# Weights packed by the host, constants waited for where they are first used, and one expert load moved ahead of a gather, in a hybrid encoder layer

## The chip, the cores and the metric

The kernel runs on one core of a Trainium2 chip. The metric is device time in microseconds of one execution, the median of several runs. The trace is of one execution, taken by the hardware profiler; its times are counted from the span's start. Engines are named as the profile does: PE is TensorE (PEld its weight loads), DVE is VectorE, ACT is ScalarE, POOL is GpSimd, SP is SyncE, which only issues DMAs here; a q behind a name (SPq) is the engine's sequencer.

## The reference

One encoder layer for 512 prompt tokens and 64 sample tokens that share the weights, all in float32:

```
h = x @ w_in                                   # (576, 1024) @ (1024, 5956)
A: HGRN2 gated linear recurrence, 4 heads, chunks of 64          -> y_hg  (576, 512)
B: sparse attention, 8 heads x 64, keys chosen by a light indexer -> o_att (576, 512)
merged = sigmoid(g_hg) * (y_hg @ w_br_hg) + sigmoid(g_att) * (o_att @ w_br_att)
x1 = LN1(alpha * x + merged @ w_out)
MoE: top 1 of 4 groups, then top 2 of the 4 SwiGLU experts in it (16 experts, D_EXPERT 256)
     h = silu(x1 @ w_gate[e]) * (x1 @ w_up[e]);   y += weight * (h @ w_down[e])
out = LN2(alpha * x1 + y)
```

The keys and values of the attention and the state of the recurrence are returned too.

## The kernel before

**Split products.** Each float32 product is made of three passes on TensorE: operands are split into a high part (written by ScalarE, `cut`, L1316) and a low part (value minus high part, written by VectorE, `low_part`, L1784), and high x high, low x high and high x low are accumulated.

**Projections.** `plan` orders the columns of the projections in groups of 256: 24 groups of w_in (one has 68 columns), 4 "branch" groups (rows of w_br_hg over rows of w_br_att) and 4 "out" groups of w_out. Group 0 comes with the inputs in `c_start`. Every other group is loaded by `load_group` (L615) into one of two raw slots of 128 partitions x 8 x 256 floats when the slot's last user has been split; one partition's share is 8 rows of 256 floats from 8 places of the matrix, and a branch group takes two DMAs. Units of a group (a 128 x 288 or a 128 x 256 result) go round three PSUM banks; ScalarE or VectorE copies a bank out, and TensorE takes the fourth unit when the first bank is free.

**Order.** Each engine's program is written out by hand in one order; other work (indexer, recurrence, attention) is put between units. SyncE's order at the start: the five pieces of `c_start`, groups 1 and 2, then the constants ident, (cached index keys, on their own semaphore), reset, pairs, small and normw, which all count on `s_const` (16 each, 80 in all), then the recurrence's state. ScalarE splits the opening input, then group 1, then waits `act.wait_ge(s_const, 80)` (L1529), then copies the first unit out (L1352). TensorE's index transposes and VectorE's decay wait for `s_const` on their own; of the constants, ScalarE reads only `small`, in `head_norms` (L1449).

**Experts.** 16 experts in order, each with its gathered tokens (up to 112 rows of 1,024 floats, gathered by GpSimd from x1 in DRAM, L1718). Per expert SyncE loads gate (8 rows of 256 floats a partition), up (the same) and down (2 rows of 1,024 floats); four slots take the experts in turn (`WS = 4`). ScalarE and VectorE split them (L1594, L2278, L1610, L2339), TensorE makes gate and up (L1210), transposes (L1219) and down (L1233); the weighted result is stored by a DMA from ScalarE (L1656). Expert e + 4's gate and up are loaded when expert e's gate and up product is done:

```
            expert_down(2)
            sp.wait_ge(s_x1d, 16 * (NT + 1))      # x1 is in DRAM
            sp.wait_ge(s_tx, NT)                  # its last transpose is done
            sp.wait_ge(m_g[0], 16)                # the first gather has landed
            expert_gate_up(3)
            expert_down(3)
            for e in range(WS, NX):
                sp.wait_ge(m_gu, e - WS + 1)
                expert_gate_up(e)
                if e > WS:
                    sp.wait_ge(m_y, e - WS)
                    expert_down(e - 1)
```

**End.** After expert 13's products SyncE loads x1 again (L752). When the results of the first 14 experts are stored and that load is there, GpSimd adds them to x1 by ten gathers (L1728); the last two experts are added by TensorE with one-hot matrices (L1285). VectorE, ScalarE and GpSimd make the last layer norm, SyncE stores it. A path for an overfull expert exists (`over > 0`) and isn't taken.

Of the kernel before, what the change touches and what calls it, by code (L numbers as in the profile page):

```python
# [14 lines left out]
P = 128  # L15
D = 1024
# [21 lines left out]
RAW = 2  # L38
# [131 lines left out]
LEVEL_PARTS = [(0, 1), (2, 3, 4), (5, 6)]  # L170


def encoder_layer(nc, x_prompt, x_sample, c_start, cache_k, cache_v, cache_idx_k, state_hgrn, w_in, hg_norm_w,
                  w_br_hg, w_br_att, w_out, ln1_g, ln1_b, ln2_g, ln2_b, w_rg, b_rg, w_re, b_re,
                  w_gate, w_up, w_down, c_ident, c_pairs, c_reset, c_lower, c_small, c_eoff, c_tid, c_order, c_iota, c_tidf,
                  y_prompt, y_sample, nk_p, nv_p, nik_p, ns_p, nk_s, nv_s, nik_s, ns_s):
    groups, units = plan()
    NG = len(groups)
# [19 lines left out]
    with ExitStack() as ctx:  # L198
# [374 lines left out]
        w_gate_e = w_gate[0].rearrange("g e (k p) f -> (g e) p k f", p=P)  # L573
        w_up_e = w_up[0].rearrange("g e (k p) f -> (g e) p k f", p=P)
        w_down_e = w_down[0].rearrange("g e (k p) d -> (g e) p k d", p=P)

        def dram_w(kind, col, width, slot):

            if kind == "in":
                return [(raw[:, slot, :, 0:width], w_in[0].rearrange("(k p) c -> p k c", p=P)[:, :, col:col + width])]  # L580
            if kind == "branch":
                return [(raw[:, slot, 0:4, 0:width], w_br_hg[0].rearrange("(k p) c -> p k c", p=P)[:, :, col:col + width]),
                        (raw[:, slot, 4:8, 0:width], w_br_att[0].rearrange("(k p) c -> p k c", p=P)[:, :, col:col + width])]
            return [(raw[:, slot, :, 0:width], w_out[0].rearrange("(k p) c -> p k c", p=P)[:, :, col:col + width])]

        raw_need = []
        landed = [0] * RAW
        for g, (kind, _, _) in enumerate(groups):
            landed[g % RAW] += 0 if g == 0 else 32 if kind == "branch" else 16
            raw_need.append(landed[g % RAW])  # L590

        def filled(engine, n):
# [18 lines left out]
        def _(sp):  # L611
# [3 lines left out]
            def load_group(g):  # L615
                if g > RAW:

                    sp.wait_ge(s_wh, g - RAW + 1)
                    sp.wait_ge(s_wl, g - RAW + 1)
                for dst, src in dram_w(*groups[g], g % RAW):  # L620
                    sp.dma_start(dst, src).then_inc(s_raw[g % RAW], 16)

            def load_gates(m):
                if m >= GLD:
# [16 lines left out]
            for g in range(2, NG):  # L641
                if units[opens[min(g, OUT0 - 1)]][1] == "br":
                    break
                if g > 2:
                    load_group(g)
                if g == 3:

                    emptied(sp, unit_of["ik", 0, 1])
                    sp.dma_start(ki2[64:128, :], kiw[0:64, :]).then_inc(s_kic, 16)
                    sp.wait_ge(s_itc, 2)  # L650
                    sp.dma_start(nik_p[0, 0].rearrange("(i p) c -> p i c", p=P), tok4[:, 0:4, 0:64]).then_inc(s_store, 16)
                    sp.dma_start(nik_s[0, 0], tok4[0:64, 4, 0:64]).then_inc(s_store, 16)
                if g == units[unit_of["aq", 0, 0]][0]:
                    sp.wait_ge(s_of, UNITS)
                    for h in range(HH):
                        sp.dma_start(ns_p[0, 0, h], S[:, 0, h, :]).then_inc(s_store, 16)
                        sp.dma_start(ns_s[0, 0, h], S[:, 1, h, :]).then_inc(s_store, 16)

                    sp.wait_ge(s_y, 1)
                    sp.dma_start(kc[:], cache_k[0, 0].rearrange("(j p) h d -> p j (h d)", p=P)).then_inc(s_kc, 16)  # L660
                    sp.dma_start(vc[:], cache_v[0, 0].rearrange("(j p) h d -> p j (h d)", p=P)).then_inc(s_kc, 16)
                if g == units[unit_of["av", 0, 0]][0]:
                    for i in range(NT):
                        emptied(sp, unit_of["kt", 0, i])
                        dst = nk_p[0, 0, i * P:(i + 1) * P] if i < 4 else nk_s[0, 0]
                        sp.dma_start(dst.rearrange("s h d -> s (h d)"), ktok[0:ROWS[i], i % 2, :]).then_inc(s_kst[i % 2], 16)
                if g == units[AT0][0] + 2:
                    sp.wait_ge(s_store, STORED)
                    for m in range(2):
                        sp.wait_ge(s_gst[m], 16 * 5)  # L670
                        load_gates(m)
                if g == units[AT0][0] + 1:
                    for j in range(2):
                        for i in range(NT):
                            emptied(sp, unit_of["av", j, i])
                    sp.dma_start(nv_p[0, 0].rearrange("(i p) h d -> p i (h d)", p=P), va[:, 0:4, :]).then_inc(s_sk, 16)
                    sp.dma_start(nv_s[0, 0].rearrange("s h d -> s (h d)"), va[0:64, 4, :]).then_inc(s_sk, 16)
# [31 lines left out]


            def expert_gate_up(e):
                sp.dma_start(wgu[e % WS][:, :, 0:F], w_gate_e[e]).then_inc(m_w[e % WS], 16)
                sp.dma_start(wgu[e % WS][:, :, F:2 * F], w_up_e[e]).then_inc(m_w[e % WS], 16)

            def expert_down(e):
                sp.dma_start(wd[e % WS][:], w_down_e[e]).then_inc(m_wd[e % WS], 16)

            def store_x1(i):
                sp.wait_ge(s_x1, i + 1)
# [16 lines left out]
            expert_down(2)  # L736
            sp.wait_ge(s_x1d, 16 * (NT + 1))
            sp.wait_ge(s_tx, NT)
            sp.wait_ge(m_g[0], 16)
            expert_gate_up(3)  # L740
            expert_down(3)

            for e in range(WS, NX):
# [11 lines left out]
            with sp.If(over > 0):  # L755

                sp.wait_ge(s_zero, 2)
                sp.dma_start(slot_d.rearrange("(p n) a -> p (n a)", p=P), zero[:]).then_inc(s_zd, 16)
                sp.wait_ge(s_sct, 16 * 2 * NT)

                sp.wait_ge(m_y, NX)
                sp.wait_ge(m_ys[0], 16 * EARLY // 2)
                sp.wait_ge(m_ys[1], 16 * EARLY // 2)
                with sp.Fori(0, NX) as e:
                    for k in range(1, BLOCKS):
                        n = (BLOCKS - 1) * e + k

                        sp.wait_ge(e_i, n)
                        sp.dma_start(wgu[0][:, :, 0:F], w_gate_e[e]).then_inc(e_w, 16)
                        sp.dma_start(wgu[0][:, :, F:2 * F], w_up_e[e]).then_inc(e_w, 16)  # L770
                        sp.dma_start(wd[0][:], w_down_e[e]).then_inc(e_w, 16)
# [22 lines left out]
        def _(pe):  # L794
# [465 lines left out]
            with pe.If(over > 0):  # L1260
                pe.wait_ge(s_ylo.sem, s_ylo.at(3))
                with pe.Fori(0, NX * (BLOCKS - 1)) as n:
# [4 lines left out]
                    pe.wait_ge(e_w, 64 * n + 64)  # L1267
# [35 lines left out]
        def _(act):  # L1303
# [144 lines left out]

            def head_norms():  # L1449

                act.wait_ge(s_msc, 2 * HH)
                link(act.activation(q[:, :, :], q[:, :, :], ACT.Ln, scale=1.0 / P, bias=small[:, 0:1]))
                act.activation(q[:, :, :], q[:, :, :], ACT.Exp, scale=-0.5).then_inc(s_rms, 1)
# [72 lines left out]
            for k in range(KD):  # L1526
                start_high(k)
            cut(1)
            act.wait_ge(s_const, 80)  # L1529
            exps_at = {unit_of["hi", 0, 4] + 3 * h + d: (h, d) for h in range(2) for d in range(3)}  # L1530
            for n in range(BR0):
                for what, x in events_of(n):
# [171 lines left out]
        def _(pool):  # L1704
# [27 lines left out]
            with pool.If(over > 0):  # L1732
# [12 lines left out]
                pool.memset(stx[:, 1:2], 0).then_inc(e_i, 1)  # L1745
                with pool.Fori(0, NX * (BLOCKS - 1)) as n:

                    pool.wait_ge(e_w, 64 * n + 64)
# [713 lines left out]
            "c_tidf": np.repeat((t[:, None] + P * np.arange(NT)[None, :]).astype(np.float32)[:, :, None], NX, axis=2)}  # L2462


def opening_inputs(inputs):


# [3 lines left out]
    return {"c_start": np.concatenate([x, w], axis=2)}  # L2471


_INS = ("x_prompt", "x_sample", "c_start", "cache_k", "cache_v", "cache_idx_k", "state_hgrn", "w_in", "hg_norm_w",
        "w_br_hg", "w_br_att", "w_out", "ln1_g", "ln1_b", "ln2_g", "ln2_b", "w_rg", "b_rg", "w_re", "b_re",
        "w_gate", "w_up", "w_down")
# [25 lines left out]
```

## Time and profile before

| | us |
|---|---|
| median of 3 runs | 789.95 (789.07 to 790.24) |
| the profiled execution | 792.53 |
| its span, first to last instruction | 790.7 |
| PE busy | 725.1 |
| DVE busy | 564.0 |
| ACT busy | 395.4 |
| POOL busy | 48.8 |

Busy times are added up over the span and overlap. The profiled execution's own time stands above its span; both are of one execution, and the median is of others. The DMA share is the mean busy share of the core's 16 DMA engines; it can pass 1.00 a little, since packets of one engine overlap.

### The profile page before, as it was taken

The numbers are of one execution on the slowest core, as the hardware profiler recorded it, in microseconds if no ns is written. First come the engines' busy times: TensorE is split into PE (matmuls) and PEld (weight loads), VectorE is DVE, ScalarE is ACT, GpSimd is POOL, SyncE is SP. The second block draws the span as 40 slices with busy tenths as digits, with TensorE's granted clock in tenths as the row PEclk, the third lists the DMA queues.
The fourth block names the chain that finished last, engine by engine and source line by source line (L and its number), as shares of the span: only waits on it lengthen the run. The fifth ranks groups of instructions, "written<-read, shape, count | busy, mean of one in ns | idle before, by whom it ended". The sixth has DMA issues, their size and how long they took to land.

```text
span 790.7 us, 13403 instructions
## 1 busy us (share of the span) xinstructions
PE 725.1 (92%) x5267; PEld 639.6 (81%) x5267; DVE 564.0 (71%) x1058; ACT 395.4 (50%) x663; POOL 48.8 (6%) x39
## 2 busy tenths in 40 slices
PE   8999999999999899899999899899789999998950
PEld 7979999999998899877788899887677777775630
DVE  4255966988794999767733566474889999887557
ACT  5347942559327233345555433111338888886621
POOL 0000000000000000000000000000011111000465
PEclk9999999999999999999999999999989999998975
DMA  8241132220431324134200891751669999999693
GB/s 291 81 147 55 54 100 61 70 70 4 142 118 49 127 69 153 61 104 162 69 32 31 276 342 54 204 193 45 227 184 350 381 376 365 386 356 368 176 178 119
DMA packets 94640, 131.06 MB, mean 166 GB/s; under 512 B 10704, under 2 KB 76240, under 8 KB 94576
## 3 DMA queue, kind: packets, MB, share of 16 engines
q1 hardware_dynamic: 87120, 106.98, 40.5%
q0 software_dynamic: 3360, 12.06, 6.1%
q10 hardware_dynamic: 4096, 11.14, 3.6%
q8 instruction: 43, 0.70, 0.4%
q14 instruction: 21, 0.17, 0.1%
HBM read 111.13 MB, written 18.89 MB: 164 GB/s over the span
## 4 chain that ended last, share of the span: by engine, by line
PE 64%; DVE 15%; DMA 7%; ACT 6%; issue 4%; SPq 2%; POOL 1%; ACTq 0%; DVEq 0%; POOLq 0%
PE pp L859 27%; PE pw L1210 10%; PE pp L1058 5%; PE pp L1233 4%; PE pp L839 3%; DMA wgu<-in_w_up_dram 3%; PE pw L918 2%; ACT w_hi L1316 2%; DVE w_lo L1784 2%; PE pw L1027 2%; PE pw L1007 2%; PE pp L991 2%; PE pp L1196 1%; DMA Gt<-ye_d,deste 1%; DVE stats L2099 1%
## 5 line engine op out<-in xcount | busy, mean ns | idle before, releaser
L859 PE MATMUL pp<-x_hi,w_hi 128*128 128x288 f32 (+1 forms) x600 | 186.6, 311 | 6.6 <-DVE w_lo L1784 3.2
L859 PE MATMUL pp<-x_lo,w_hi 128*128 128x288 f32 (+1 forms) x600 | 178.1, 297 | 0.0
L859 PE MATMUL pp<-x_hi,w_lo 128*128 128x288 f32 (+1 forms) x600 | 177.9, 297 | 0.0
L859 PEld LDWEIGHTS pp<-x_hi,w_hi 128*128 128x128 f32 (+1 forms) x600 | 114.2, 190 | 15.0 <-issue 9.8
L859 PEld LDWEIGHTS pp<-x_lo,w_hi 128*128 128x128 f32 (+1 forms) x600 | 113.3, 189 | 0.2
L859 PEld LDWEIGHTS pp<-x_hi,w_lo 128*128 128x128 f32 (+1 forms) x600 | 113.0, 188 | 0.0
L1784 DVE TENSOR_TENSOR w_lo<-w_raw,w_hi 128x2048 fp32r<-128x2048 f32 (+1 forms) x29 | 64.8, 2234 | 30.5 <-ACT w_hi L1316 30.3
L2278 DVE TENSOR_TENSOR glo<-wgu,ghi 128x1024 fp32r<-128x1024 f32 x64 | 76.6, 1218 | 5.9 <-ACT ghi L1594 5.7
L1594 ACT ACTIVATE ghi<-wgu 128x1024 fp32r<-128x1024 f32 x64 | 65.6, 1054 | 4.1 <-DMA wgu<-in_w_up_dram 4.1
L1718 POOL DMA_INDIRECT xg<-x_d,stok x16 | 17.5, 1094 | 690.9 <-DVE stok L2328 576.4
L1210 PE MATMUL pw<-ghi,xTh 128*112 128x512 f32 x128 | 52.5, 410 | 6.3 <-issue 6.1
L1316 ACT ACTIVATE w_hi<-w_raw 128x2048 fp32r<-128x2048 f32 (+1 forms) x29 | 54.0, 1863 | 4.5 <-ACT gring L1352 4.4
L1210 PE MATMUL pw<-glo,xTh 128*112 128x512 f32 x128 | 51.3, 401 | 0.0
L1210 PE MATMUL pw<-ghi,xTl 128*112 128x512 f32 x128 | 51.2, 400 | 0.0
L839 PE MATMUL pp<-w_hi,x_hi 128*128 128x256 f32 (+1 forms) x160 | 45.2, 282 | 0.0
L839 PE MATMUL pp<-w_lo,x_hi 128*128 128x256 f32 (+1 forms) x160 | 45.1, 282 | 0.0
L839 PE MATMUL pp<-w_hi,x_lo 128*128 128x256 f32 (+1 forms) x160 | 45.1, 282 | 0.0
L2339 DVE TENSOR_TENSOR dlo<-wd,dhi 128x1024 fp32r<-128x1024 f32 x30 | 35.4, 1221 | 11.5 <-ACT dhi L1610 11.5
L859 PE MATMUL pp<-y_hi,w_hi 128*128 128x288 f32 x128 | 38.1, 298 | 2.9 <-DVE gring L2068 2.9
L859 PE MATMUL pp<-y_hi,w_lo 128*128 128x288 f32 x128 | 37.8, 295 | 0.0
L1210 PEld LDWEIGHTS pw<-ghi,xTh 128*112 128x112 f32 x128 | 22.8, 178 | 15.6 <-issue 8.7
L1907 DVE TENSOR_REDUCE AT<-Gm 64x64 f32<-64x448 f32 x36 | 34.4, 956 | 0.9
(357 smaller groups left out, 1630.9 us busy)
## 6 DMA issues: line engine op xcount, KB each, us to landing
w_raw<-in_w_in_dram SPq DMA_DIRECT2D x22, 1024.0 KB, 5.6
wgu<-in_w_gate_dram SPq DMA_DIRECT2D x16, 1024.0 KB, 12.5
wgu<-in_w_up_dram SPq DMA_DIRECT2D x16, 1024.0 KB, 15.4
wd<-in_w_down_dram SPq DMA_DIRECT2D x16, 1024.0 KB, 15.4
ye_d<-ysb ACTq DMA_DIRECT2D x14, 448.0 KB, 6.8
gates_d<-gring ACTq DMA_DIRECT2D x16, 288.0 KB, 2.1
w_raw<-in_w_out_dram SPq DMA_DIRECT2D x4, 1024.0 KB, 7.1
start<-in_c_start_dram SPq DMA_DIRECT2D x3, 832.0 KB, 8.1
```

What stands on the lines that cost most here:

```text
L839: mm = pe.matmul(pp[0:r, b, 0:GW], lx[:, k, part * P:part * P + r], rw[:, g % 2, k, :], start=(k == 0 and y == 0), stop=(k == last and y = ...
L859: mm = pe.matmul(pp[0:wide, b, 0:HT], lw, rx, start=(k == 0 and y == 0), stop=(k == last and y == 2))
L1058: mm = pe.matmul(pp[0:r, 2 * b + j // 2, GW * (j % 2):GW * (j % 2 + wide)], lx[:, k, i * P:i * P + r], w, start=(k == 0 and y == 0), stop= ...
L1210: mm = pe.matmul(pw[0:CAP, e % 2, :], lx[:, k, :], rw[:, k, :], start=(k == 0 and y == 0), stop=(k == KD - 1 and y == 2))
L1233: mm = pe.matmul(ppf[1][0:CAP, half * 512:(half + 1) * 512], lh[:, f, :], rw[:, half * 512:(half + 1) * 512], start=(f == 0 and y == 0), s ...
L1316: act.activation(w_hi(g)[:, :, 0:width], raw[:, g % RAW, :, 0:width], ACT.Copy).then_inc(s_wh, 1)
L1594: act.activation(ghi[e % 2][:, 2 * n:2 * n + 2, :], wgu[e % WS][:, 2 * n:2 * n + 2, :], ACT.Copy).then_inc(m_gh, 1)
L1718: pool.indirect_dma_start(xg[0:CAP, j, :], None, x1_d, bass.IndirectOffsetOnAxis(ap=stok[0:CAP, e:e + 1], axis=0)).then_inc(m_g[j], 16)
L1784: dve.tensor_tensor(w_lo(g)[:, :, 0:width], raw[:, g % RAW, :, 0:width], w_hi(g)[:, :, 0:width].bitcast(F32), ALU.subtract).then_inc(s_wl, 1)
L1907: ins = dve.tensor_reduce(AT[lo:lo + HALF, u % 2, lo:lo + HALF], Gm[lo:lo + HALF].rearrange("p l t -> p t l"), AX.X, ALU.add)
L2278: dve.tensor_tensor(glo[e % WS][:, 2 * n:2 * n + 2, :], wgu[e % WS][:, 2 * n:2 * n + 2, :], ghi[e % 2][:, 2 * n:2 * n + 2, :].bitcast(F32) ...
L2339: dve.tensor_tensor(dlo[e % WS][:, f, :], wd[e % WS][:, f, :], dhi(e)[f][:].bitcast(F32), ALU.subtract).then_inc(m_dl, 1)
```

## The change

The host lays the weights out as SBUF holds them: `w_all` has one block of 128 x 8 x 256 floats for each projection group, `w_gu` one of 128 x 8 x 512 for each expert (gate next to up), `w_dn` one of 128 x 2 x 1,024. A group is one DMA (a branch group too), gate and up are one DMA, and the semaphores count accordingly. ScalarE's wait for the constants moves to `head_norms`. SyncE waits for the two loads of cached index keys before it adds a third DMA on their semaphore. The fourth expert's gate and up are issued ahead of the wait for the first gather.

```diff
-            if kind == "in":
-                return [(raw[:, slot, :, 0:width], w_in[0].rearrange("(k p) c -> p k c", p=P)[:, :, col:col + width])]
...
-                for dst, src in dram_w(*groups[g], g % RAW):
-                    sp.dma_start(dst, src).then_inc(s_raw[g % RAW], 16)
+                width = groups[g][2]
+                sp.dma_start(raw[:, g % RAW, :, 0:width], w_all[g][:, :, 0:width]).then_inc(s_raw[g % RAW], 16)
...
                     emptied(sp, unit_of["ik", 0, 1])
+                    sp.wait_ge(s_kic, 32)
                     sp.dma_start(ki2[64:128, :], kiw[0:64, :]).then_inc(s_kic, 16)
...
             def expert_gate_up(e):
-                sp.dma_start(wgu[e % WS][:, :, 0:F], w_gate_e[e]).then_inc(m_w[e % WS], 16)
-                sp.dma_start(wgu[e % WS][:, :, F:2 * F], w_up_e[e]).then_inc(m_w[e % WS], 16)
+                sp.dma_start(wgu[e % WS][:], w_gu[e]).then_inc(m_w[e % WS], 16)
 
             def expert_down(e):
-                sp.dma_start(wd[e % WS][:], w_down_e[e]).then_inc(m_wd[e % WS], 16)
+                sp.dma_start(wd[e % WS][:], w_dn[e]).then_inc(m_wd[e % WS], 16)
...
             sp.wait_ge(s_tx, NT)
+            expert_gate_up(3)
             sp.wait_ge(m_g[0], 16)
-            expert_gate_up(3)
             expert_down(3)
...
             def head_norms():
 
+                act.wait_ge(s_const, 80)
                 act.wait_ge(s_msc, 2 * HH)
...
             cut(1)
-            act.wait_ge(s_const, 80)
...
             def gate_up_high(e, n):
                 if n == 0:
-                    act.wait_ge(m_w[e % WS], 32 * (e // WS + 1))
+                    act.wait_ge(m_w[e % WS], 16 * (e // WS + 1))
...
+def laid_out(inputs):
+    groups, _ = plan()
+    rows = {"in": inputs["w_in"][0], "out": inputs["w_out"][0],
+            "branch": np.concatenate([inputs["w_br_hg"][0], inputs["w_br_att"][0]], axis=0)}
+    w_all = np.zeros((len(groups), P, KD, GW), np.float32)
+    for g, (kind, col, width) in enumerate(groups):
+        w_all[g, :, :, 0:width] = rows[kind][:, col:col + width].reshape(KD, P, width).transpose(1, 0, 2)
+    gate, up = (inputs[n][0].reshape(NX, KD, P, F).transpose(0, 2, 1, 3) for n in ("w_gate", "w_up"))
+    return {"w_all": w_all, "w_gu": np.concatenate([gate, up], axis=3),
+            "w_dn": inputs["w_down"][0].reshape(NX, 2, P, D).transpose(0, 2, 1, 3)}
```

## Rows read from the trace of the kernel before

**Rows 1.** The page: busy time of PE, DMA share by slice, packet counts.

```profile
PE 725.1 (92%) x5267; PEld 639.6 (81%) x5267; DVE 564.0 (71%) x1058; ACT 395.4 (50%) x663; POOL 48.8 (6%) x39
...
DMA  8241132220431324134200891751669999999693
...
DMA packets 94640, 131.06 MB, mean 166 GB/s; under 512 B 10704, under 2 KB 76240, under 8 KB 94576
```

**Rows 2.** The chain that ended last: start us, us, what ran or was waited for.

```profile
493.85 7.01 DMA w_raw<-in_w_out_dram
...
577.76 4.44 DMA xg<-x_d,stok
...
682.91 5.78 PE pw L1210 x24
...
698.59 20.33 DMA wgu<-in_w_up_dram
...
742.01 1.58 POOL Gt L1728
```

**Rows 3.** Timeline of ACT: start us, us, instruction [idle before, what ended it].

```profile
18.93 1.02 ACT L1352 ACTIVATE qi<-pp 128x288 f32<-128x288 f32 x3 [4.12 <-DMA normw<-in_hg_norm_w_dram]
...
718.94 2.01 ACT L1594 ACTIVATE ghi<-wgu 128x1024 fp32r<-128x1024 f32 x2 [4.09 <-DMA wgu<-in_w_up_dram]
```

**Rows 4.** Timeline of PE, at the opening, the output projection and experts 13 to 15.

```profile
19.39 0.40 PE L859 MATMUL pp<-x_hi,w_hi 128*128 128x288 f32 x1 [2.16 <-ACT qi L1352]
...
505.27 0.36 PE L1058 MATMUL pp<-wo_hi,m_hi 128*128 128x256 f32 x1 [2.43 <-DVE wo_lo L1784]
...
711.59 0.46 PE L1210 MATMUL pw<-ghi,xTh 128*112 128x512 f32 x1
...
724.96 0.74 PE L1210 MATMUL pw<-ghi,xTh 128*112 128x512 f32 x1 [1.77 <-issue]
...
736.74 0.46 PE L1210 MATMUL pw<-ghi,xTh 128*112 128x512 f32 x1
```

**Rows 5.** Windows: stretch, its length, busy us of engines, granted PE clock, DMA share, GB/s.

```profile
5.00:9.50 4.50, 4.01 (x16) 3.96 (x17) 2.33 (x5) 2.66 (x7) 0.00 (x0) 1.00 1.00 401
20.00:23.40 3.40, 3.40 (x16) 3.40 (x15) 0.00 (x0) 0.00 (x0) 0.00 (x0) 0.51 0.92 300
...
650.00:700.00 50.00, 49.35 (x243) 37.55 (x242) 44.99 (x49) 42.85 (x53) 6.00 (x6) 1.00 1.06 371
...
724.90:729.90 5.00, 4.94 (x12) 3.61 (x13) 5.00 (x6) 4.16 (x5) 0.00 (x0) 0.50 1.02 405
729.90:733.00 3.10, 3.10 (x16) 2.32 (x15) 0.93 (x1) 0.00 (x0) 0.00 (x0) 1.00 1.03 422
```

**Rows 6.** DMA from 16.45 to 16.95 us: packets by size, cumulative.

```profile
DMA packets 137, 0.18 MB, mean 362 GB/s; under 512 B 49, under 2 KB 100, under 8 KB 137
```

**Rows 7.** Timeline of SP's DMA issues: start us, time the issue took, what.

```profile
3.58 5.10 SPq L621 DMA_DIRECT2D w_raw<-in_w_in_dram  x2
8.72 3.49 SPq L630 DMA_DIRECT2D ident<-in_c_ident_dram  x1
...
565.05 0.47 SPq L720 DMA_DIRECT2D x_d<-xr  x1
...
582.28 0.37 SPq L712 DMA_DIRECT2D wgu<-in_w_gate_dram  x1
...
722.62 0.64 SPq L752 DMA_DIRECT2D Gt<-x_d  x1
```

**Rows 8.** DMA issues by line: count, KB each, median us from issue to landing.

```profile
w_raw<-in_w_in_dram SPq DMA_DIRECT2D x22, 1024.0 KB, 5.6
...
x_d<-xr SPq DMA_DIRECT2D x1, 256.0 KB, 4.7
```

**Rows 9.** The page: the queue of 16 KB instruction loads: packets, MB, share.

```profile
q8 instruction: 43, 0.70, 0.4%
```

More of the change, by code:

```diff
@@ L170, with encoder_layer @@
 LEVEL_PARTS = [(0, 1), (2, 3, 4), (5, 6)]
-def encoder_layer(nc, x_prompt, x_sample, c_start, cache_k, cache_v, cache_idx_k, state_hgrn, w_in, hg_norm_w,
-                  w_br_hg, w_br_att, w_out, ln1_g, ln1_b, ln2_g, ln2_b, w_rg, b_rg, w_re, b_re,
-                  w_gate, w_up, w_down, c_ident, c_pairs, c_reset, c_lower, c_small, c_eoff, c_tid, c_order, c_iota, c_tidf,
+def encoder_layer(nc, x_prompt, x_sample, c_start, cache_k, cache_v, cache_idx_k, state_hgrn, hg_norm_w,
+                  ln1_g, ln1_b, ln2_g, ln2_b, w_rg, b_rg, w_re, b_re,
+                  w_all, w_gu, w_dn, c_ident, c_pairs, c_reset, c_lower, c_small, c_eoff, c_tid, c_order, c_iota, c_tidf,
                   y_prompt, y_sample, nk_p, nv_p, nik_p, ns_p, nk_s, nv_s, nik_s, ns_s):
@@ L572, in encoder_layer @@
         slot_v = slot_d.rearrange("(b s e) a -> e b s a", e=NX, b=BLOCKS)
[L573 to L577, printed above, removed]
-            if kind == "in":
-                return [(raw[:, slot, :, 0:width], w_in[0].rearrange("(k p) c -> p k c", p=P)[:, :, col:col + width])]
[L581 to L584, printed above, removed]
         raw_need = []
         landed = [0] * RAW
-        for g, (kind, _, _) in enumerate(groups):
-            landed[g % RAW] += 0 if g == 0 else 32 if kind == "branch" else 16
+        for g in range(NG):
+            landed[g % RAW] += 0 if g == 0 else 16
             raw_need.append(landed[g % RAW])
@@ L768, in _ @@
                         sp.wait_ge(e_i, n)
-                        sp.dma_start(wgu[0][:, :, 0:F], w_gate_e[e]).then_inc(e_w, 16)
-                        sp.dma_start(wgu[0][:, :, F:2 * F], w_up_e[e]).then_inc(e_w, 16)
-                        sp.dma_start(wd[0][:], w_down_e[e]).then_inc(e_w, 16)
+                        sp.dma_start(wgu[0][:], w_gu[e]).then_inc(e_w, 16)
+                        sp.dma_start(wd[0][:], w_dn[e]).then_inc(e_w, 16)
                         sp.dma_start(stx[0:CAP, 0:1], slot_v[e, k], allow_slow_non_contiguous=True).then_inc(e_w, 16)
@@ L1266, in _ @@
                     mm.then_inc(m_t, 1)
-                    pe.wait_ge(e_w, 64 * n + 64)
+                    pe.wait_ge(e_w, 48 * n + 48)
                     pe.wait_ge(m_xh, NX + n + 1)
@@ L1746, in _ @@
                 with pool.Fori(0, NX * (BLOCKS - 1)) as n:
-                    pool.wait_ge(e_w, 64 * n + 64)
+                    pool.wait_ge(e_w, 48 * n + 48)
                     pool.tensor_tensor(stx[0:CAP, 1:2], stx[0:CAP, 0:1], zcol[0:CAP], ALU.add).then_inc(e_ix, 1)
@@ L2462, in constants @@
             "c_tidf": np.repeat((t[:, None] + P * np.arange(NT)[None, :]).astype(np.float32)[:, :, None], NX, axis=2)}
+def laid_out(inputs):
+    import numpy as np
+    groups, _ = plan()
[7 more added lines that the diff above has]
+            "w_dn": inputs["w_down"][0].reshape(NX, 2, P, D).transpose(0, 2, 1, 3)}
 def opening_inputs(inputs):
@@ L2471, in opening_inputs @@
     return {"c_start": np.concatenate([x, w], axis=2)}
-_INS = ("x_prompt", "x_sample", "c_start", "cache_k", "cache_v", "cache_idx_k", "state_hgrn", "w_in", "hg_norm_w",
-        "w_br_hg", "w_br_att", "w_out", "ln1_g", "ln1_b", "ln2_g", "ln2_b", "w_rg", "b_rg", "w_re", "b_re",
-        "w_gate", "w_up", "w_down")
+_INS = ("x_prompt", "x_sample", "c_start", "cache_k", "cache_v", "cache_idx_k", "state_hgrn", "hg_norm_w",
+        "ln1_g", "ln1_b", "ln2_g", "ln2_b", "w_rg", "b_rg", "w_re", "b_re")
 _OUTS = ((1, TP, D), (1, TS, D),
@@ L2491 @@
     source = {name: _np.ascontiguousarray(inputs[name]) for name in _INS}
+    source.update({name: _np.ascontiguousarray(a) for name, a in laid_out({n: _np.asarray(a) for n, a in inputs.items()}).items()})
     source.update(constants())
```

## Prediction

> **What bounds the kernel now.** I read the page first, then the chain of waits, then the engines' timelines at the places the chain pointed to, then windows for the DMA rate. The page shows a kernel of matmuls: TensorE is busy 725.1 of 790.7 us and the DMA engines are full in one stretch only, the expert loop near the end [rows 1]. So most of a DMA change is hidden under TensorE, and it is worth only what the waits that end with a DMA are worth. The chain has few of them ahead of the last gathers [rows 2]. Four matter here: the constants' landing at 18.9 us, seen on the engines as ScalarE idle for 4.12 us ahead of its first copy [rows 3] and TensorE idle for 2.16 us behind it [rows 4]; the load of the last output-projection group, 7.01 us from 493.85 [rows 2]; the first token gather, 4.44 us from 577.76 [rows 2]; and one expert's up weights, 20.33 us from 698.59 [rows 2]. The w_in groups end no wait of the chain: their loads are asked for a whole group ahead.
>
> **The part on DMA rate.** Two windows give the price of a packet on one of 16 engines [rows 5]. From 5.0 to 9.5 only the opening input moves, in rows of 832 floats (3,328 bytes): 401 GB/s at a share of 1.00, so 25.1 GB/s an engine and 133 ns a packet. From 20.0 to 23.4 only a weight group moves, in rows of 256 floats (1,024 bytes): 300 GB/s at 0.92, so 326 at a full share and 50.3 ns a packet. The line through both is 13.6 ns plus 0.0358 ns a byte. It gives 160 ns at 4 KB; 729.9 to 733.0, where nearly all is 4 KB rows, has 422 GB/s at 1.03, 410 at a full share, which is 160 ns as well. Extended (an estimate, no row is that long on this queue): 307 ns at 8 KB, 600 ns at 16 KB.
>
> A 1 MB group then takes 1024 x 50.3 / 16 = 3.22 us of all engines before and 128 x 307 / 16 = 2.46 after, 0.76 less. An expert's gate and up take 2048 x 50.3 / 16 = 6.44 before and 128 x 600 / 16 = 4.80 after; its down 2.56 and 2.46; its gather and its result store, 112 rows of 4 KB each, 2.24 in both. One expert is 11.24 us of DMA before and 9.50 after. The first agrees with 4.06 MB at the 371 GB/s of 650 to 700, 10.95 [rows 5].
>
> Whether a partition's 8 rows become one packet is not given by the diff alone. The table c_pairs is 7 rows of 64 floats a partition, contiguous on both sides as the packed weights are; in the half microsecond in which it moves, 51 packets lie between 512 bytes and 2 KB, and taking 37 of 2,304 bytes (reset) out of 0.18 MB leaves about 1.9 KB for each, near the 1,792 of a merged row and far from 256 [rows 6]. I take it that rows merge.
>
> **Opening.** ScalarE waits at L1529 for all five constants, though its first copy needs only a full bank. TensorE's idle of 2.16 us ended at 19.39, so its last opening matmul ended at 17.23; it started 0.46 us after ScalarE did (18.93 to 19.39) [rows 3, 4]. Without the wait the copy starts at 17.23 at the latest, or some 0.3 us sooner since bank 0 is filled two matmuls ahead of the last: TensorE starts at 17.4 to 17.7, 1.7 to 2.0 us sooner; I take 1.8. Behind the idle the granted clock was 0.51 from 20.0 to 23.4 (1.2 instead of 2.4 GHz) with TensorE busy throughout [rows 5]; with an idle of some 0.4 us I expect no fall, worth 3.4 x 0.49 = 1.7. Opening: 3.5, between 1.7 and 3.7. Queued behind the wait was all of ScalarE; in its new place (head norms, at the end of the recurrence) it is met at once, as is SyncE's new wait on the cached index keys, whose load stands next to the constants' and is asked for only after two more groups. The index transposes keep their own wait for the constants, four units of 24 matmuls later. Late next would be group 2's weights: they were issued ahead of the constants on the same queue (SyncE stood 5.10 us on groups 1 and 2 and 3.49 on the constants' first) [rows 7], and ScalarE wants them only after its fourth copy, near 21 us. The smaller number of packets lets SyncE go on sooner; that helps or costs nothing.
>
> **Weight groups.** Only the last output group is on the path: issued at 493.85 when its slot came free, landed 7.01 later, then ScalarE's and VectorE's splits, and TensorE idle for 2.43 us ahead of 505.27 [rows 2, 4]. If only the data time shrinks, it saves 0.76; if the load also falls to what a 1 MB w_in group takes (5.6, less 0.76) [rows 8], 2.17; the cap is 2.43. I take 1.5, the middle of the first two, as the surplus over 5.6 has no cause in a row. The branch groups become one DMA instead of two; nothing waits for them, so nothing, and at most 0.76 if that cover were gone.
>
> **The fourth expert's load.** SyncE comes to it when the last x1 store has landed, 565.05 + 4.7 = 569.75 [rows 7, 8], instead of 582.28 behind the gather [rows 7]. One 2 MB DMA moves past the wait for the gather, and past nothing else; expert 3's down stays behind it. It is through at 569.75 + 4.8 + some 2 = 576.5, ahead of the gather at 577.76 [rows 2]. At the old 6.44 it would end at 578.2 and the gather would share half a microsecond. Cost 0, at most 0.5. Expert 3 was not late, so the gain is a queue that is emptier when expert 4's load is released; alone I give it nothing.
>
> **Expert loop.** TensorE's undisturbed step is (711.59 - 682.91) / 3 = 9.56 us, expert 10 to expert 13 [rows 2, 4]; VectorE is busy 44.99 of 50 [rows 5], so that step stays. Expert 14 breaks it: 724.96 instead of 721.15, and 736.74 for expert 15 instead of 730.71. That is 6.0 us: 3.8 of waiting, and 2.2 because TensorE, idle before, ran its first 12 matmuls at a granted 0.50 [rows 5]. ScalarE stood 4.09 us until 718.94 for expert 14's up [rows 3], so it wanted it at 714.85. The load is released when expert 10's gate and up end, 682.91 + 5.78 = 688.7 [rows 2], 26.2 us ahead of the need; it landed at 698.59 + 20.33, 30.2 after the release. Of these 30.2, (11.24 - 9.56) x 10.5 = 17.6 is the lag that some 10.5 experts piled up, 12.6 the load itself and what stands before it. At 9.50 the lag is nothing and 13.6 us are left over. The stall comes back only above 9.56 + 13.6 / 10.5 = 10.85 us an expert. So all 6.0 is gained. It reaches the end: expert 13's result copy (737.07) follows expert 14's last transposes, and its store releases the ten gathers at 742.01 [rows 2]. These also need the x1 load, issued at 722.62 behind a blocked SyncE [rows 7] though released at 717.3; unblocked, 2 MB at the 4 KB price (5.1) plus latency lands near 725, 11 us ahead of 736. VectorE's tail is unchanged.
>
> **Sum.** 3.5 + 1.5 + 6.0 = 11.0. The profiled execution took 792.53 (span 790.7, 1.8 around it): 781.5. The runs' median is 789.95, 2.6 below that execution: 779.0.
>
> **A rule that speaks against the last term.** With 422 GB/s in a window [rows 5] I let memory carry 4.06 MB in 9.5 us, 428 GB/s, a little over anything shown. The Trainium skill's HBM Reference (Specifications) gives a core 358 GB/s as its share, and about 425 when it streams alone. By the share an expert would take 11.35 us and the stall would stay (the second rival's time); by 425 it takes 9.56 and is gone. The trace's 422 disagrees with the share as a limit here.
>
> **Rivals.**
> - *Rows don't merge.* Each of a partition's 8 rows stays a packet: weight groups stay at 1 KB, gate and up go to 2 KB (13.6 + 73.3 = 87 ns, 5.57 us), an expert takes 10.37, below 10.85, so the stall goes and only the 1.5 is lost: 780.5. Against it, the c_pairs packets [rows 6]. Chance 0.12. The Trainium skill's DMA: Bandwidth & Descriptors (Why a DMA increments its semaphore by 16 and not by 1) says that one descriptor moves one contiguous run of the last dimension; taken by the shape in the program, that is this rival, and the trace's c_pairs disagrees.
> - *The rate doesn't rise.* The loop keeps to its 371 GB/s: 10.95 an expert, at the edge of 10.85, and once TensorE waits the clock may fall too. With the whole stall back: 785.0. For it, two flat windows of the loop; against it, 422. Chance 0.08.
> - *The clock falls in the opening all the same:* 1.7 less, 780.7. Chance 0.12.
> - *Long packets are slow (slower than before).* Instruction packets are the only 16 KB ones: 43 took 0.4% of 16 x 790.7 us, 1.18 us each [rows 9]. At that price gate and up take 9.4 us, an expert 14.1, and expert 14 comes some 36 us late: about 817. It decides from an expert time of 11.24 + 5.0 / 10.5 = 11.7, that is 875 ns for a 16 KB packet. Against it: they are of another kind and queue, and the line through this queue's packets gives 600. Chance 0.04.
> - Other new waits (a gather or an instruction fetch queued behind long packets), 2 to 4 us: 782. Chance 0.06.
>
> **How the numbers follow.** The forecast has 0.58. Its own bounds are 1.7 to 3.7, 0.76 to 2.43 and 6.0: 777.8 to 781.5 and a little to each side. The range 776 to 785 takes in all rivals but the slow one. Below 0.2% (1.6 us) this measurement tells no change. The slow rival gives slower 0.04; packets of 800 to 900 ns would end within 0.2%, 0.03, taken from the other cases; faster 0.93.
>
> **What would show it.** Right: no constant ends a wait of ScalarE; TensorE starts its fourth unit near 17.6 and the clock stays at 1.00 to 30 us; the last output load lands within 6.3; the packet count under 2 KB falls from 76,240 to some 12,750 [rows 1] (62 loads of 1,024 packets go; the 68-column group's short rows stay); the loop's DMA share falls below 1; experts 13, 14 and 15 start 9.56 apart; the x1 load ends no wait. Wrong: packets of 1 and 2 KB, a DMA share that stays at 1.05, ScalarE still waiting on gate and up, or the first gather over 5 us.

## The result, and the profile after

| | before | after | ratio (95% interval) |
|---|---|---|---|
| median of 7 runs each, us | 790.24 (789.07 to 794.61) | 787.50 (784.68 to 789.85) | 0.9952 (0.9930 to 0.9974) |
| profiled execution, us | 792.53 | 784.68 | |
| span, us | 790.7 | 782.9 | |

The change is faster by 0.5%: 2.7 us between the medians, 3.8 by the ratio, where 11.0 was forecast; the time lies above the range of 776 to 785. The two profiled executions differ by 7.85, since the one of before is 2.3 above its median and the one of after 2.8 below. That gap already says that what these two profiles show side by side is not what the change is worth.

The page of after: engines, DMA share by slice, packets. The rows merged: of 76,240 packets under 2 KB [rows 1] 12,432 are left.

```profile
PE 721.9 (92%) x5267; PEld 636.6 (81%) x5267; DVE 564.1 (72%) x1058; ACT 395.4 (51%) x663; POOL 49.0 (6%) x39
...
DMA  9231131110331314034010691550677999999783
...
DMA packets 34672, 131.06 MB, mean 167 GB/s; under 512 B 10384, under 2 KB 12432, under 8 KB 26672
```

The chain of after (start us, us, what), beside [rows 2]: the last output load takes 6.31 and not 7.01, the gather is unhurt, and experts 10 to 14 follow each other every 9.53 to 9.58 us with no load between them.

```profile
492.50 6.31 DMA w_raw<-in_w_all_dram
...
575.69 4.30 DMA xg<-x_d,stok
...
680.72 5.76 PE pw L1196 x24
...
690.30 5.79 PE pw L1196 x24
...
699.84 5.76 PE pw L1196 x24
...
709.41 5.79 PE pw L1196 x24
...
718.94 5.79 PE pw L1196 x24
```

ScalarE's timeline of after, beside [rows 3]. No constant ends a wait any more, but the third part of the opening input is taken up late:

```profile
9.08 0.42 ACT L1348 ACTIVATE w_hi<-start 128x256 fp32r<-128x256 f32 x1 [2.74 <-DMA start<-in_c_start_dram]
...
19.23 1.02 ACT L1338 ACTIVATE qi<-pp 128x288 f32<-128x288 f32 x3 [3.59 <-PE pp L799]
```

In the kernel before ScalarE took the same part up 0.83 us sooner:

```profile
8.25 0.42 ACT L1362 ACTIVATE w_hi<-start 128x256 fp32r<-128x256 f32 x1 [1.84 <-DMA start<-in_c_start_dram]
```

TensorE's timeline of after, beside [rows 4]: the idle of 2.16 us ahead of the fourth unit is 0.23, that ahead of the output projection 1.73 instead of 2.43. A new one of 1.84 stands inside the opening.

```profile
10.12 0.66 PE L799 MATMUL pp<-x_hi,w_hi 128*128 128x288 f32 x3 [1.84 <-ACT x_hi L1349]
...
19.69 0.40 PE L845 MATMUL pp<-x_hi,w_hi 128*128 128x288 f32 x1 [0.23 <-ACT qi L1338]
...
503.22 0.36 PE L1044 MATMUL pp<-wo_hi,m_hi 128*128 128x256 f32 x1 [1.73 <-DVE wo_lo L1770]
```

Windows of after (stretch, length, busy us of the engines, granted clock, DMA share, GB/s), beside [rows 5]. The opening input moves at 330 GB/s and not 401, the clock's fall (to 1.2 GHz) has moved from about 20 us to between 11 and 15, and the expert loop moves 376 GB/s where 428 was counted on.

```profile
5.00:9.50 4.50, 3.08 (x18) 2.48 (x18) 2.19 (x4) 1.44 (x5) 0.00 (x0) 1.00 0.94 330
11.20:14.60 3.40, 3.40 (x18) 3.40 (x18) 3.40 (x7) 3.22 (x8) 0.00 (x0) 0.57 1.12 391
20.00:23.40 3.40, 3.40 (x28) 3.40 (x27) 0.00 (x0) 0.45 (x2) 0.00 (x0) 1.00 0.41 171
650.00:700.00 50.00, 49.29 (x239) 37.23 (x238) 45.01 (x48) 42.16 (x52) 5.07 (x6) 1.00 1.02 376
```

### The profile page after: what moved, and what is told of

Read it like the earlier page. It is cut to its first block, busy times and chain, and to the rows that moved or that the text cites. A ratio compares the mean times of both kernels' runs of the same rounds, so it can differ in the third digit from the quotient of the medians.

```text
span 782.9 us, 13384 instructions
## 1 busy us (share of the span) xinstructions
PE 721.9 (92%) x5267; PEld 636.6 (81%) x5267; DVE 564.1 (72%) x1058; ACT 395.4 (51%) x663; POOL 49.0 (6%) x39
## 2 busy tenths in 40 slices
DMA packets 34672, 131.06 MB, mean 167 GB/s; under 512 B 10384, under 2 KB 12432, under 8 KB 26672
## 4 chain that ended last, share of the span: by engine, by line
PE 68%; DVE 15%; ACT 5%; DMA 5%; issue 4%; POOL 1%; SPq 0%; ACTq 0%; DVEq 0%; POOLq 0%
PE pp L845 27%; PE pw L1196 11%; PE pp L1044 5%; PE pp L1219 5%; PE pp L825 3%; PE pw L904 2%; DVE w_lo L1770 2%; ACT w_hi L1302 2%; PE pw L1013 2%; PE pw L993 2%; PE pp L977 2%; PE pp L1182 1%; DMA Gt<-ye_d,deste 1%; DVE stats L2085 1%; PE pp L799 1%
```

## The experiments

All ratios are to the kernel before on the same chip. The three kernels with one part of the change each (constants, dense groups, experts' weights) also have SyncE's new wait on the cached index keys.

**The changed kernel again** (no edit).

> The changed kernel once more, unedited. Theory A (every step works in the one profile of it, and what is missing is that the two profiles were not typical: the one of the kernel before was 2.3 us above its median, the one of the changed kernel 2.8 us below its own): median 786.5 to 788.5, and in this profile the expert loop again has no wait for gate and up, while the clock falls once more than in the first profile (each fall of 3.41 us costs up to 1.7 us). Theory B (the first profile is typical and the seven runs were disturbed): median within 785.5, the profile like the first within 1 us in every stretch.

Measured: 785.77, ratio 0.9950 (0.9928 to 0.9972). Its profile (783.16) has no wait for expert weights, TensorE's fourth unit at 17.12 and no clock fall in the opening. Neither theory holds as put: the median lies between the two, and the two profiles differ by 2.6 us at the fourth unit alone. TensorE's timeline of this second profile:

```profile
17.12 0.40 PE L845 MATMUL pp<-x_hi,w_hi 128*128 128x288 f32 x1 [0.23 <-ACT qi L1338]
```

**The constants' wait alone.**

```diff
             cut(1)
-            act.wait_ge(s_const, 80)
...
             def head_norms():
+                act.wait_ge(s_const, 80)
```

> The kernel before with only the constants' wait moved. By the prediction's sum 3.5 us less than before, ratio 0.9956: TensorE's fourth opening unit starts near 17.6 us and the clock stays at 1.00 behind it. Rival (the opening hangs on the landing of the third part of the opening input, 8.3 to 9.1 us, and on where the clock falls behind the wait for it): 0 to 1.8 us less, ratio 0.998 to 1.000, with a fall of the clock ahead of 20 us in place of the one behind it.

Measured: 787.35, ratio 0.9974 (0.9953 to 0.9995), 2.1 us: between the two, with an interval that holds the 3.5 as well as most of the rival's range. The profile shows the forecast's mechanism: the fourth unit at 17.35 where 17.4 to 17.7 was foretold, an idle of 0.24, and no fall of the clock up to 30 us. ScalarE's and TensorE's timelines of this kernel:

```profile
16.89 1.02 ACT L1353 ACTIVATE qi<-pp 128x288 f32<-128x288 f32 x3 [2.11 <-PE pp L814]
```

```profile
17.35 0.40 PE L860 MATMUL pp<-x_hi,w_hi 128*128 128x288 f32 x1 [0.24 <-ACT qi L1353]
```

**The dense groups alone** (`w_all`, the rest as before).

> The kernel before with only the dense weight groups packed (8 KB rows). By the prediction's sum 1.5 us less than before, ratio 0.998; by the changed kernel's profile 0.7 less, as its last output load took 6.31 us and not 7.01. Rival (group 1 and 2 as long packets take the rate from the opening input, whose third part landed 0.8 us later in the changed kernel's profile): the same or up to 1 us slower, ScalarE's third opening conversion at 9.0 us or later instead of 8.25.

Measured: 788.49, ratio 0.9979 (0.9963 to 0.9995), 1.7 us. The last output load took 6.53 us. The third part of the input was taken up at 8.60, later than in any profile of a kernel with the groups unpacked (7.39 to 8.25); the rival's slower time did not come, but a small cost of this kind would be hidden in the 1.7.

**The experts' weights alone** (`w_gu` and `w_dn`, the rest as before).

> The kernel before with only the experts' weights packed (gate and up as one load of 16 KB rows, down as 8 KB rows). By the prediction's sum 6.0 us less than before, ratio 0.9924, the expert loop steps by 9.56 to its end. Rival (the stall at expert 14 stood in the one profile of the kernel before that was 2.3 us above its median, and in a usual run is smaller or absent): 1.5 to 4 us less, ratio 0.995 to 0.998, though the loop shows no wait here either.

Measured: 788.80, ratio 0.9981 (0.9964 to 0.9999), 1.5 us. The forecast 6.0 (0.9924) lies outside the interval. The loop shows no wait, but its rate has not moved. The same window in the kernel with packed experts:

```profile
620.00:720.00 100.00, 98.61 (x476) 74.69 (x475) 90.23 (x105) 84.57 (x103) 10.72 (x10) 1.00 1.01 376
```

**The kernel before, two more profiles** (no edit).

> The kernel before, unedited, for a second profile of it. The prediction's reading (the stall at expert 14 belongs to the kernel): ScalarE waits some 4 us for expert 14's up weights again, and experts 14 and 15 start some 6 us late. The rival (the loop runs at the edge, and only some runs fall over it): no wait at ScalarE for gate and up, the up weights of expert 14 land 0 to 3 us ahead of their need, as in the two profiles with the old expert loads taken so far (2.1 and 1.2 us ahead).

> The kernel before, unedited, a third profile. As for the second: a wait of some 4 us at expert 14 by the prediction's reading, none by the rival. Whichever it is, the opening has TensorE idle for 1.7 to 2.2 us behind the constants, and the clock falls behind it in about two of three profiles.

Measured: 789.86 and 791.13, neither with any wait for expert weights. The rival's reading fits. The window of the third profile of before:

```profile
620.00:720.00 100.00, 98.61 (x476) 74.64 (x475) 90.25 (x105) 84.35 (x103) 10.73 (x10) 1.00 1.06 375
```

Five profiles with the old expert loads (these two, the constants alone, the groups alone, and all but the experts, below) have no stall of more than 0.2 us; only the one that the prediction read has it. How near they are to it shows in expert 15 of the kernel with packed groups: SyncE issues the up weights at 706.13, the issue takes 16.2 us to land (722.33), and ScalarE takes them up at 722.36, 9.77 us behind expert 14's where the usual step is 9.6. SyncE's timeline, the issue's row and ScalarE's timeline:

```profile
706.13 5.37 SPq L703 DMA_DIRECT2D wgu<-in_w_up_dram  x1
```

```profile
wgu<-in_w_up_dram SPq DMA_DIRECT2D x1, 1024.0 KB, 16.2
```

```profile
712.59 2.00 ACT L1584 ACTIVATE ghi<-wgu 128x1024 fp32r<-128x1024 f32 x2
...
722.36 1.06 ACT L1584 ACTIVATE ghi<-wgu 128x1024 fp32r<-128x1024 f32 x1
```

So this expert waited too, for some 0.2 us. Worked out in the same way, expert 15's weights are 0.4 to 1.2 us early in the other four, and 1.5 to 3.0 early in the changed kernel, its second profile and the one with only the experts packed. In those four (and in the one with only the experts packed) the clock fell once near expert 1 (7.33 to 7.35 us for its gate and up instead of 5.8), which put the need off by 1.5 us; with the same landings and no such fall the four would have been 0.3 to 1.1 late, an estimate. The kernel with packed groups and the execution that stalled had no such fall. In the latter expert 14's weights landed 14.6 us behind expert 13's, in the five 10.4 to 10.9; its rate of 700 to 720 us was 348 GB/s at the same share, theirs 368 to 383. Expert 15's followed after 8.2 us, against 11.0 to 11.1 in the five, so most of the lateness was that one load's. What slowed it is open. The windows of the stalled execution:

```profile
700.00:720.00 20.00, 19.95 (x97) 15.12 (x96) 14.26 (x15) 13.95 (x18) 1.21 (x2) 1.00 1.06 348
620.00:700.00 80.00, 78.66 (x385) 59.75 (x384) 72.26 (x85) 67.57 (x83) 9.46 (x9) 1.00 1.06 373
```

**All but the experts' weights.** The changed kernel with the old expert loads:

```diff
-                sp.dma_start(wgu[e % WS][:], w_gu[e]).then_inc(m_w[e % WS], 16)
+                sp.dma_start(wgu[e % WS][:, :, 0:F], w_gate_e[e]).then_inc(m_w[e % WS], 16)
+                sp.dma_start(wgu[e % WS][:, :, F:2 * F], w_up_e[e]).then_inc(m_w[e % WS], 16)
```

> The changed kernel with the experts' weights loaded as before (three loads of 1 KB and 4 KB rows an expert); the groups, the constants' wait and the early load of expert 3 stay changed. By the prediction's terms it is 6.0 us behind the changed kernel, some 792 us, no faster than before. By the parts measured alone (1.5 us for the experts, of medians) it is 0.5 to 2 us behind the changed kernel: ratio 0.995 to 0.998 to the kernel before.

Measured: 787.06, ratio 0.9961 (0.9943 to 0.9979). That is 0.1% behind the changed kernel's 0.9952 and 0.9950. Packing the experts measures 1.5 us alone and 0.8 on top of the rest; given their intervals neither is far from nothing, and the 1.5 reaches at most 2.8, so 6.0 is excluded.

**Half of the gate in 512-byte rows.** Is the old loop at its edge?

```diff
-                sp.dma_start(wgu[e % WS][:, :, 0:F], w_gate_e[e]).then_inc(m_w[e % WS], 16)
+                for h in range(2):
+                    sp.dma_start(wgu[e % WS][:, :, h * F // 2:(h + 1) * F // 2],
+                                 w_gate_e[e][:, :, h * F // 2:(h + 1) * F // 2]).then_inc(m_w[e % WS], 16)
```

> The kernel before with each expert's gate loaded as two halves, rows of 512 bytes: by the packet line 32 ns each in place of 50 for twice as many, 0.87 us more of all DMA engines an expert, 12.1 in place of 11.24. If the old loop runs at its edge (some 1 to 2 us to spare at expert 14 in a usual run), the lag of 0.87 x 10.5 = 9 us more must show in full: waits of 6 to 9 us in sum by expert 14 and the time 7 to 12 us longer, ratio 1.009 to 1.015. If the loop had room and the stall of the one profile was a hiccup of something else, under 3 us, ratio below 1.004.

Measured: 796.98, ratio 1.0102 (1.0067 to 1.0136). ScalarE waits 10.0 us in experts 12, 13 and 14, somewhat more than the 6 to 9 expected. Its timeline, and the loop's window:

```profile
699.51 2.01 ACT L1595 ACTIVATE ghi<-wgu 128x1024 fp32r<-128x1024 f32 x2 [2.36 <-DMA wgu<-in_w_up_dram]
...
713.24 2.01 ACT L1595 ACTIVATE ghi<-wgu 128x1024 fp32r<-128x1024 f32 x2 [5.61 <-DMA wgu<-in_w_up_dram]
...
723.43 2.01 ACT L1595 ACTIVATE ghi<-wgu 128x1024 fp32r<-128x1024 f32 x2 [2.07 <-DMA wgu<-in_w_up_dram]
```

```profile
620.00:720.00 100.00, 92.76 (x448) 69.84 (x447) 85.05 (x100) 79.59 (x98) 11.64 (x10) 0.99 1.08 349
```

At 349 GB/s the 4.06 MB of an expert take 11.6 us, at 375 10.8, at 381 10.7. So the old loop runs at its edge, and the changed loop little below it. The prediction's edge, 10.85, fits, but in part by luck: it was worked out with 11.24 us an expert, and the same working with its own other value, 10.95, leaves 15.6 of the 30.2 us for the load itself and gives an edge of 9.56 + (26.2 - 15.6) / 10.5 = 10.57.

**What holds the loop's rate?** Three kernels made from the changed one: with plain rows of x1 in place of the gathered ones, with the gathers cut to 32 columns, and with every result stored twice. The first two leave out the right tokens' values, so their results are not the layer's.

```diff
-                pool.indirect_dma_start(xg[0:CAP, j, :], None, x1_d, bass.IndirectOffsetOnAxis(...)).then_inc(m_g[j], 16)
+                pool.dma_start(xg[0:CAP, j, :], x1_d[0:CAP]).then_inc(m_g[j], 16)
```

> The changed kernel with each expert's token gather replaced by a plain load of the first 112 rows of x1: the same bytes, but the choice of tokens is left out, every expert computes on the same rows. If the scattered gather holds the loop's DMA at some 380 GB/s, the rate of 620 to 720 us rises to 400 or more while it is behind, the 16 KB rows come down from 0.70 to some 0.61 us, and expert 15's gate and up land 4 us or more ahead of their need. If the limit is in what all the streams together may move, rate and row time stay.

```diff
+                wide = D if e < 2 else 32
+                pool.dma_start(xg[0:CAP, j, 0:wide], x1_d[0:CAP, 0:wide]).then_inc(m_g[j], 16)
```

> The changed kernel with the token loads of experts 2 to 15 cut to 32 columns of the first 112 rows: 0.45 MB an expert less, the tokens' values left out. The demand falls from 4.06 to 3.6 MB per step of 9.55 us, 378 GB/s. If gathers and loads share a ceiling of some 380 GB/s, the loop just keeps up: the rate of 620 to 720 us stays near 375, expert 15's gate and up land 4 us or more ahead, the 16 KB rows stay above 0.65 us. If the gather is what slows the long rows, they come down to some 0.61 us and the DMA share falls under 0.93.

```diff
-                act.dma_start(ye_v[e], ysb[0:CAP, e % 2, :]).then_inc(m_ys[e % 2], 16)
+                for to in (ye_v, yx_v):
+                    act.dma_start(to[e], ysb[0:CAP, e % 2, :]).then_inc(m_ys[e % 2], 16)
```

> The changed kernel with every expert's result stored twice, the second time to a scratch of its own: 0.45 MB of writes more an expert, 4.5 MB a step. If the stores are what slows the loads, the rate of 620 to 720 us falls clearly below 381 GB/s and the 16 KB rows go above 0.75 us. If only the sum counts, the rate stays at 375 to 385, the lag grows by some 1.2 us an expert, and expert 14 or 15 waits for its weights by 5 us or more.

Measured: 784.41 (ratio 0.9914), 785.60 (0.9943) and 793.61 (1.0042). The loop's window in the changed kernel's second profile, with plain rows, without the gathers, and with two stores:

```profile
620.00:720.00 100.00, 98.58 (x476) 74.68 (x475) 89.30 (x103) 85.70 (x105) 9.82 (x9) 1.00 1.01 381
```

```profile
620.00:720.00 100.00, 98.08 (x475) 74.39 (x473) 89.45 (x103) 85.51 (x104) 4.65 (x9) 1.00 1.01 371
```

```profile
620.00:720.00 100.00, 98.59 (x477) 74.65 (x476) 89.35 (x103) 85.38 (x104) 4.73 (x9) 1.00 0.95 355
```

```profile
620.00:720.00 100.00, 95.00 (x461) 72.05 (x460) 86.86 (x99) 82.22 (x101) 10.01 (x9) 1.00 1.01 407
```

Plain rows do not help the rate: 371, and experts 14 and 15 even waited, 0.77 and 0.65 us. So the scatter of the gather is not what holds it. (Why this kernel's three runs are still below the changed kernel's, 0.9914 against 0.9950, no row says.) Without the gathers the loop keeps up (share 0.95, expert 15's weights 16 us early), but the weights' queue moved 23.4 GB/s an engine (620 to 700 us), against 23.8 in the changed kernel's second profile: the gathers take room, and do not slow the long rows. With two stores the sum rises to 407, so neither "the stores slow the loads" nor "only the sum counts" holds as put; the time went to ScalarE, which waited up to 2.2 us an expert for a result buffer. Of 4.06 MB an expert 3.60 are read from memory: 338 GB/s of reads at 381, 324 at 407 (3.60 of 4.52 MB). What keeps the loop's reads near 330 stays open. A run without the result stores was not tried: the gathers at the end would read rows that nothing has written.

**Group 2 behind the constants.**

```diff
             load_group(1)
-            load_group(2)
...
+            load_group(2)
             for g in range(2, NG):
```

> The changed kernel with group 2's load issued behind the constants and the states. If group 2's 8 KB rows, queued behind the opening input, hold it up (its third part is taken up at 7.9 to 9.1 us with packed groups, at 7.4 to 8.3 without), the third part is taken up at 7.4 to 8.3 again and the time falls by some 0.6 us. If not, the take-up scatters as before and the time is the changed kernel's within 0.1%; group 2 must still land by 21 us.

Measured: 787.23, ratio 0.9948 (0.9923 to 0.9973), no change; third part taken up at 9.08. So group 2's place in the queue is not what holds up the opening input. That packed groups do so is not ruled out, since group 1, packed too, still stood ahead: the six profiles with unpacked groups take up the third part at 7.39 to 8.25 us (mean 7.98) and move 399 to 419 GB/s from 5.0 to 9.5 us, the ten with packed groups take it up at 7.92 to 9.24 (mean 8.63) and move 330 to 410. A kernel with group 1 alone unpacked was not run.

**The last output group in a slot of its own.** This grew out of the idle of 1.4 to 1.7 us that is left ahead of the output projection. Besides what is shown, the load of expert 0's gate and up moves behind the last splits, and VectorE's last split waits for the mixing.

```diff
+                if g == NG - 1:
+                    sp.wait_ge(s_m, 4)
+                    sp.dma_start(rawx[:], w_all[g]).then_inc(s_st, 16)
+                    return
...
-            for g in range(OUT0, NG):
+            for g in (OUT0, OUT0 + 1, OUT0 + 3, OUT0 + 2):
                 load_group(g)
```

> The changed kernel with the last output-projection group loaded into 8 KB of its own (free once four mixed blocks are done, some 25 us ahead of its old slot). If the load is what TensorE waits for ahead of the output projection (1.4 to 1.7 us idle in the two profiles of the changed kernel), that idle goes and the time falls by 1.4 to 1.7 us against the changed kernel, ratio to the kernel before 0.993. Rival (the splits or the mixing are late next): less than 0.5 us.

> Both edits together on the changed kernel: 1.4 to 2.3 us below it if both theories hold, ratio to the kernel before 0.992 to 0.993; within 0.5 us of it if neither does.

Measured: 783.37, ratio 0.9901 (0.9878 to 0.9924), and 784.65, 0.9913 (0.9888 to 0.9937). The first beats both kernels: its interval ends below that of the change. ScalarE's timelines of the changed kernel, where the last split waits 6.9 us for its load, and of the one with the slot, where the three splits follow each other:

```profile
498.83 1.92 ACT L1302 ACTIVATE wo_hi<-w_raw 128x2048 fp32r<-128x2048 f32 x1 [6.93 <-DMA w_raw<-in_w_all_dram]
```

```profile
487.98 1.90 ACT L1308 ACTIVATE w_hi<-w_raw 128x2048 fp32r<-128x2048 f32 x1
489.78 1.90 ACT L1308 ACTIVATE wo_hi<-w_raw 128x2048 fp32r<-128x2048 f32 x1
491.59 1.90 ACT L1308 ACTIVATE wo_hi<-w_rawx 128x2048 fp32r<-128x2048 f32 x1
```

TensorE has no idle there any more. The median is 2.4 to 4.1 us below the changed kernel's two medians, and 3.9 below that of the kernel with group 2 late, which is as fast as the changed one and ran on the same chip; 1.4 to 1.7 of it is the idle, the rest has no row.

## Why the prediction was wrong

**The step that failed is the expert loop's 6.0 us**, in the words "an expert is 11.24 us of DMA before and 9.50 after" and "so all 6.0 is gained". In its place the runs show some 10.8 us an expert before and 10.7 after, a stall in one profile of six, and 1.5 us for packing the experts alone. Both ends are off, and so is what the stall costs.

- *9.50 after.* The price of long packets, 600 ns for 16 KB, was drawn from windows with one stream and carried into the loop. Where packed weights move alone it is near the mark: 411 GB/s at a share of 0.98, in the changed kernel's second profile, is 26.2 GB/s an engine, 625 ns for 16 KB. In the loop, 381 at 1.01 is 23.6 GB/s an engine, 695 ns; the old rows had 375 at 1.06, 22.1. So long packets are 7% better at equal share there, the share sinks by 5%, and 1.6% is left, not 18%. Rates of single profiles with old and new loads are 375 to 379 (368 in the one that stalled) and 376 to 381. That is the premise of the rival "the rate doesn't rise", held at 0.08; the stall that this rival expected back did not come. The windows of packed weights alone (second profile of the changed kernel) and of 1 KB rows alone (third profile of before):

```profile
503.00:509.00 6.00, 6.00 (x53) 6.00 (x52) 5.06 (x10) 0.30 (x1) 0.00 (x0) 1.00 0.98 411
```

```profile
509.00:513.00 4.00, 4.00 (x36) 4.00 (x35) 3.83 (x8) 0.29 (x1) 0.00 (x0) 1.00 1.09 386
```

- *11.24 before.* It was summed from packets; the windows' 10.95 stood beside it [rows 5] and was the better value. At 10.8 the old loop is just at the edge, and one profile in six fell over it.
- *"It reaches the end".* Not in full. From the start of expert 13's gate and up to the end of the span the stalled profile takes 79.1 us, the five others with the old loads 74.0 to 75.5 (mean 74.8): the 6.0 of expert 15's start are some 4.3 at the end. If one run in six has it, taking it away is worth 0.7 on average, an estimate from six profiles.
- *The subtraction.* The profile read was 2.6 above the median. The stall was part of that surplus, and the prediction took off both: the 6.0 for the stall, and then the 2.6. (The second profile of before has no stall but two more falls of the clock, at 504 and 597 us: it starts expert 13 2.5 us later than the stalled one and still ends 2.7 us earlier.)
- The rule weighed there: the Trainium skill's HBM Reference (Specifications) gives a core 358 GB/s as its share and about 425 when it streams alone. The prediction set the share aside on one window of 422. The loop's 371 to 381 lie nearer to the share, but neither figure is shown as its limit: weights alone moved 411, and the loop with two stores 407.

**Opening, 3.5.** The mechanism is right, and in six of ten profiles the size nearly so; the rest go another way. With the wait, TensorE's fourth unit starts at 18.84 to 19.39 (six profiles), and the clock falls behind it in five. Without it, six of ten profiles start it at 17.12 to 18.00 with no fall, as forecast; in four, the changed kernel's own among them, it starts at 19.16 to 19.85, since the fall comes at about 11 us. With 1.7 for a fall that is 3.1 us in the first kind (19.16 + 1.4 - 17.44, means) and 1.0 in the second, some 2.3 in all; the constants alone measured 2.1 (0.4 to 3.7). The rival "the clock falls all the same" had 0.12 and came in four of ten, by another door: TensorE, at full clock from its first matmul, ran out of input. All four have packed groups and take up the third part at 8.55 us or later. The prediction put the packed groups' effect on the opening at nothing ("that helps or costs nothing"); the later take-up with them (8.63 against 7.98, means) speaks against that, and no run isolates it.

**Last output load, 1.5.** Right in kind, mis-sized: 7.0 us (6.65 to 7.26, six profiles) became 6.3 (5.98 to 6.53, eight), and the idle behind it 2.4 became 1.7. That is 0.7, the lower bound; the surplus over a w_in group's load did not go.

**The fourth expert's load, 0.** No cost is seen: issued at 566.83, gather 4.30 against 4.44. No run isolates it.

**The rest of the list.** In the profile of the changed kernel the fourth unit (19.69) and the clock were not as foretold, in its second profile (17.12) they were. Packets merge, 12,432 against 12,750 foretold. The Trainium skill's DMA: Bandwidth & Descriptors (Why a DMA increments its semaphore by 16 and not by 1) says that one descriptor moves one contiguous run of the last dimension, which, taken by the shape in the program, spoke for the other rival; the packets disagree. Further, no constant ends a wait of ScalarE; the experts' steps are even; the x1 load is issued at 715.23, lands 15.2 us later (at 730.4, where 725 was foretold), and ends no wait. The loop's share did not fall below 1: that line of the list was the one that told.

Put together: 2.3 + 0.7 + 0.7 is 3.7; the ratio says 3.8 (2.1 to 5.5). These terms are read from profiles. The three parts run alone add up to 5.3, each known to within about 1.5, so the runs do not tell the two sums apart.

## What to carry to other kernels

Before a stall is priced, ask whether the median run has it: a profile slower than its median may owe that to the very stall, and a second profile settles it. A rate at a DMA share of 1 belongs to the whole mix of streams: in these windows rows longer than 1 KB bought 6% for weights moving alone (386 to 411 GB/s) and 1 to 2% in the mix, so a price taken from one stream should not be carried into another mix unmeasured. And the load that waited for its slot was better moved to other memory than made shorter: 0.7 us by packing, 1.4 to 1.7 more of idle by an early slot.

## What was not expected of the hardware

- Twice the stores raised the loop's total from 381 to 407 GB/s.
- The opening's clock depends on how it begins. In eight of the sixteen profiles the first opening matmuls ran at full clock (0.66 us for three, against 1.09 at half, 1.2 GHz); seven of these ran dry ahead of the third part of the input. An idle of 1.39 to 1.96 us there (four profiles) was followed by a fall at about 11 us, one of 0.70 to 1.20 (three) was not. Where they began at half clock, TensorE had 0.94 us of idle at most and no fall came there. With the constants' wait moved, such an opening has its fourth unit at 17.12 to 18.00, a full-clock one without a fall at 17.35 and 17.44, and one with a fall at 19.16 to 19.85: the slower start costs less than the fall.
- The take-up of the opening input's third part scatters: from 7.4 to 8.3 us with unpacked groups, from 7.9 to 9.2 with packed ones.
- Behind the opening the granted clock fell to half again for some 3.4 us near 270, 334, 505 and 595 us, in some profiles and not in others, none to three times a profile. At 1.7 us each this is as large as the terms of the forecast.
